# Eight small tables in one load of 4 KB rows, and row vectors loaded once and copied by GpSimd

**Trace summary.** How to read it: one execution, slowest core, us unless ns; L and a number is a source line. 1 busy time by engine, 2 the same in 40 slices (tenths; PEclk the granted TensorE clock), 3 DMA queues, 4 the chain that set the end, 5 groups by cost and what they waited for, 6 DMA issues and landing times.

```text
span 1559.9 us, 14083 instructions; the slowest of 8 cores (1550.2 to 1559.9 us)
## 1 busy us (share of the span) xinstructions
PE 1212.2 (78%) x5510; PEld 843.1 (54%) x5510; DVE 1186.9 (76%) x853; ACT 979.9 (63%) x773; POOL 27.2 (2%) x47
## 2 busy tenths in 40 slices
PE   1699886799987898877766677998878777767765
PEld 1588654477654666555444344686545444544443
DVE  2556978776788877777777779866988777877777
ACT  2443756665676666766666645765767767766664
POOL 1000110000000000000000000000000000000000
PEclk8799888999998999999999988999989999999998
DMA  9555499997999999999999999997999999999995
GB/s 297 172 191 172 161 298 338 340 341 243 307 338 339 333 343 329 345 336 338 345 335 343 337 330 319 342 341 254 330 339 337 345 334 342 341 338 346 336 339 189
DMA packets 68100, 484.39 MB, mean 311 GB/s; under 512 B 8425, under 2 KB 8740, under 8 KB 10318
## 3 DMA queue, kind: packets, MB, share of 16 engines
q1 hardware_dynamic: 63936, 463.01, 87.3%
q0 software_dynamic: 3040, 19.68, 4.2%
q10 hardware_dynamic: 1060, 0.82, 0.2%
HBM read 481.53 MB, written 1.95 MB: 310 GB/s over the span
## 4 chain that ended last, share of the span: by engine, by line
DMA 39%; PE 31%; DVE 20%; ACT 7%; issue 2%; ACTq 0%; DVEq 0%
DMA RAW<-in_w_layer 34%; DVE WLOW L1009 15%; PE ps L376 8%; PE ps L377 7%; ACT WHIGH L710 7%; PE ps L392 3%; DMA BAND<-in_band 3%; PE ps L641 2%; PE ps L619 2%; DMA RAW<-in_w_memory 1%; PE ps L452 1%; DMA RAW<-in_w_first 1%; PE ps L453 1%; PE ps L454 1%; PE ps L434 1%
## 5 line engine op out<-in xcount | busy, mean ns | idle before, releaser
L1009 DVE TENSOR_TENSOR WLOW<-RAW,WHIGH 128x2048 fp32r<-128x2048 f32 x438 | 998.7, 2296 | 237.6 <-ACT WHIGH L710 235.9
L710 ACT ACTIVATE WHIGH<-RAW 128x2048 fp32r<-128x2048 f32 x438 | 828.0, 1908 | 275.4 <-DMA RAW<-in_w_layer 223.5
L376 PE MATMUL ps<-WHIGH,QS 128*104 128x512 f32 x720 | 306.4, 426 | 91.5 <-DVE WLOW L1009 82.2
L376 PE MATMUL ps<-WHIGH,HS 128*104 128x512 f32 x512 | 213.2, 416 | 112.2 <-DVE WLOW L1009 109.2
L377 PE MATMUL ps<-WLOW,QS 128*104 128x512 f32 x720 | 292.7, 407 | 0.0
L376 PEld LDWEIGHTS ps<-WHIGH,QS 128*104 128x104 f32 x720 | 125.9, 175 | 177.6 <-DVE WLOW L1009 94.9
L377 PE MATMUL ps<-WLOW,HS 128*104 128x512 f32 x512 | 203.4, 397 | 0.0
L376 PEld LDWEIGHTS ps<-WHIGH,HS 128*104 128x104 f32 x512 | 86.8, 170 | 193.7 <-DVE WLOW L1009 156.3
L376 PE MATMUL ps<-WHIGH,XS 128*104 128x512 f32 x304 | 131.0, 431 | 30.9 <-DVE WLOW L1009 26.9
L377 PEld LDWEIGHTS ps<-WLOW,QS 128*104 128x104 f32 x720 | 126.3, 175 | 38.8
L377 PE MATMUL ps<-WLOW,XS 128*104 128x512 f32 x304 | 126.0, 415 | 0.0
(11 more groups left out here) (194 smaller groups left out, 879.1 us busy)
## 6 DMA issues: line engine op xcount, KB each, us to landing
RAW<-in_w_layer SPq DMA_DIRECT2D x320, 1024.0 KB, 21.0
RAW<-in_w_memory SPq DMA_DIRECT2D x64, 1024.0 KB, 14.8
RAW<-in_w_first SPq DMA_DIRECT2D x43, 1024.0 KB, 9.4
RAW<-in_w_mem_out SPq DMA_DIRECT2D x8, 1024.0 KB, 20.2
MEM_V<-in_mem_v POOLq DMA_DIRECT2D x2, 2048.0 KB, 20.4
MEM_KT<-in_mem_kt POOLq DMA_DIRECT2D x2, 2048.0 KB, 12.4
RAW<-in_w_pool SPq DMA_DIRECT2D x4, 1024.0 KB, 21.2
GB<-in_ln_g POOLq DMA_DIRECT2D x6, 416.0 KB, 8.3
```

Of the source, the lines that this page charges most:

```text
L376: MM(out, x, high[:, cols], start=(j == 0 and kk == 0), stop=False)
L710: A(WHIGH[:, n % HIGH_SLOTS, 0:width], RAW[:, raw_slot(c1), 0:width], ACT.Copy).then_inc(chunk_high, 1)
L1009: V.tensor_tensor(WLOW[:, raw_slot(c1), 0:width], RAW[:, raw_slot(c1), 0:width], WHIGH[:, n % HIGH_SLOTS, 0:width].bitcast(f32), ALU.subtr ...
```

**Old kernel.**

| what | value |
|---|---|
| time, median of 3 runs | 1561.46 us (1558.33 to 1561.72) |
| profiled execution, span of the slowest core | 1559.9 us |
| spans of the 8 cores | 1550.2 to 1559.9 us |
| busy: TensorE, VectorE, ScalarE, GpSimd | 78%, 76%, 63%, 2% |
| moved by DMA | 484.39 MB, 311 GB/s over the span |
| packets of the queue of the table loads | 1060, 0.82 MB |
| the eight tables together | 380 KB |
| own rows X: two loads, issue to landing | 9.5 and 11.0 us |
| first use of X by VectorE | at 222.3 us |
| one GpSimd multiply of 128 x 2080 | 4.61 us |

**Task.**

```python
def layer_norm(x, g, b):
    mu = jnp.mean(x, -1, keepdims=True)
    var = jnp.mean(jnp.square(x - mu), -1, keepdims=True)
    return (x - mu) * lax.rsqrt(var + LN_EPS) * g + b

def trunk(x, t_past, mem_k, mem_v, conv_buf, h0, ckv_past, kpe_past, pool_buf, W):
    for l in range(2):                  # D_MODEL = 2048, hidden 8192
        if l % 2 == 0:                  # RG-LRU and latent attention, with rms_norm(c_q, q_norm_g)
            mix, ... = rec_attn_mixer(x, ..., W['q_norm_g'][0], ...)
        else:                           # pooling over 2, 4, 8, 16 frames, times pool_scale
            mix, pb = pool_mixer(x, pos, pool_buf[0], W['pool_w'][0], W['pool_scale'][0])
        x = layer_norm(DN_ALPHA * x + mix, W['ln_g'][l, 0], W['ln_b'][l, 0])
        x = layer_norm(DN_ALPHA * x + cross_attention(x, mem_k[l], mem_v[l], ...), W['ln_g'][l, 1], W['ln_b'][l, 1])
        x = layer_norm(DN_ALPHA * x + sq_relu_mlp(x, ...), W['ln_g'][l, 2], W['ln_b'][l, 2])
```

**Change tried.** Host code packs the eight tables into one array of 128 rows of 1024 words, which one load brings in; the tiles become parts of it. Gains, offsets, the query norm's gain and the pool scale are loaded as one row into partition 0, and GpSimd then copies the row to 52 partitions with partition_broadcast, for layer norms in eight pieces of 512 columns. The gain and the offset of a norm are one row of 4096 in memory.

```diff
@@ -133,6 +133,9 @@
 C_CONVW, C_CONVB, C_GA, C_GX, C_LAM, C_H0, C_KVG, C_KEEP, C_STATE = 0, 32, 40, 48, 56, 64, 72, 74, 75
 C_PARAMS = C_STATE + LT * PAD
 
+TABLE_WORDS = 1024
+TABLE_AT = {"ident": 0, "sums": 128, "band": 184, "cos_own": 392, "sin_own": 424, "params": 456, "mask": 568, "swap": 960}
+
 
 def build(nc, a, o):
     f32, f32r = mybir.dt.float32, mybir.dt.float32r
@@ -166,14 +169,16 @@
     X = at("X", [P, D], "X", 0)
     GB = at("GB", [P, 2, D], "GB", 0)
     Y = at("Y", [P, 4, 512], "Y", 0)
-    ID = at("ID", [P, P], "CONST", 0)
-    SUM = at("SUM", [P, OWN], "CONST", 512)
-    BAND = at("BAND", [P, 4, OWN], "CONST", 736)
-    COS_OWN = at("COS_OWN", [P, 32], "CONST", 1568)
-    SIN_OWN = at("SIN_OWN", [P, 32], "CONST", 1696)
-    PRM = at("PRM", [P, C_PARAMS], "CONST", 1824)
-    MASK = at("MASK", [P, KEYS], "CONST", 2272)
-    SWAP = at("SWAP", [P, ROPE], "CONST", 3840)
+    TABLES = at("TABLES", [P, TABLE_WORDS], "CONST", 0)
+    table = lambda name, n: TABLES[:, TABLE_AT[name]:TABLE_AT[name] + n]
+    ID = table("ident", P)
+    SUM = table("sums", OWN)
+    BAND = table("band", 4 * OWN).rearrange("p (g n) -> p g n", g=4)
+    COS_OWN = table("cos_own", 32)
+    SIN_OWN = table("sin_own", 32)
+    PRM = table("params", C_PARAMS)
+    MASK = table("mask", KEYS)
+    SWAP = table("swap", ROPE)
     ONES = at("ONES", [P, P], "CONST", 4096)
     SMALL = at("SMALL", [P, 256], "SMALL", 0)
     STATS, MOMENTS = SMALL[:, 0:24].rearrange("p (q n) -> p q n", q=4), SMALL[:, 24:26]
@@ -512,7 +517,7 @@
             window_product("ckv", i)
         window_product("kpe", 0)
         pe.wait_ge(sem("own_low"), 1)
-        pe.wait_ge(sem("tables_in"), 16 * 8)
+        pe.wait_ge(sem("tables_in"), 16)
         run_tile("cq", 0, latent_sums)
         window_product("u", 0)
         fold_tile("cq", 0)
@@ -693,10 +698,7 @@
         A = nc.scalar.activation
         state = {"split": 0}
 
-        for dst, src in ((ID[:, :], "ident"), (SUM[0:PAIR, :], "sums"), (PRM[:, :], "params"), (MASK[0:PAIR, :], "mask"),
-                         (SWAP[0:ROPE, :], "swap"), (COS_OWN[0:OWN, :], "cos_own"), (SIN_OWN[0:OWN, :], "sin_own"),
-                         (BAND[0:OWN + PBUF, :, :], "band")):
-            act.dma_start(dst, a[src]).then_inc(sem("tables_in"), 16)
+        act.dma_start(TABLES[:, :], a["tables"]).then_inc(sem("tables_in"), 16)
 
         def ahead(c, room=HIGH_SLOTS):
 
@@ -922,7 +924,9 @@
         pool.wait_ge(sem("own_low"), 1)
         for dst, src in ((RESET[:, :], "reset"), (COS_W[0:ROPE, :], "cos_window"), (SIN_W[0:ROPE, :], "sin_window")):
             G.dma_start(dst, a[src]).then_inc(sem("window_tables"), 16)
-        G.dma_start(CQ_G[0:OWN, :], a["q_norm_g"].broadcast_to([OWN, QL])).then_inc(sem("cq_g_in"), 16)
+        G.dma_start(CQ_G[0:1, :], a["q_norm_g"]).then_inc(sem("cq_g_row_in"), 16)
+        pool.wait_ge(sem("cq_g_row_in"), 16)
+        G.partition_broadcast(CQ_G[0:OWN, :], CQ_G[0:1, :], OWN).then_inc(sem("cq_g_in"), 1)
         pool.wait_ge(post_ready, post["uq", 2] + 1)
         G.dma_start(GATE_W[:, :, :], a["w_gates"].rearrange("p (g n) -> p g n", g=2 * LT)).then_inc(sem("gate_w_in"), 16)
 
@@ -947,8 +951,12 @@
         def gains(ln):
 
             n = LNS.index(ln)
-            for m, src in enumerate((a["ln_g"], a["ln_b"])):
-                G.dma_start(GB[0:OWN, m, :], src[n:n + 1, :].broadcast_to([OWN, D])).then_inc(sem("gains_in"), 16)
+            G.dma_start(GB[0:1, :, :], a["ln_gb"][n:n + 1]).then_inc(sem("gain_row_in"), 16)
+            pool.wait_ge(sem("gain_row_in"), 16 * (n + 1))
+            for m in range(2):
+                for q in range(4):
+                    cols = slice(512 * q, 512 * q + 512)
+                    G.partition_broadcast(GB[0:OWN, m, cols], GB[0:1, m, cols], OWN).then_inc(sem("gains_in"), 1)
 
         def normalised(ln):
 
@@ -977,7 +985,11 @@
             G.dma_start(MEM_RAW[:, :, :], a["mem_t"][:, 4 * q:4 * q + 4, :]).then_inc(sem("mem_in"), 16)
         pool.wait_ge(sem("mem_out"), 1)
         G.dma_start(o["mem_out"], MEM_OUT[:, :, :, :]).then_inc(sem("stored"), 16)
-        G.dma_start(POOL_SCALE[0:OWN, :], a["pool_scale"].broadcast_to([OWN, D])).then_inc(sem("pool_scale_in"), 16)
+        G.dma_start(POOL_SCALE[0:1, :], a["pool_scale"]).then_inc(sem("pool_scale_row_in"), 16)
+        pool.wait_ge(sem("pool_scale_row_in"), 16)
+        for q in range(4):
+            cols = slice(512 * q, 512 * q + 512)
+            G.partition_broadcast(POOL_SCALE[0:OWN, cols], POOL_SCALE[0:1, cols], OWN).then_inc(sem("pool_scale_in"), 1)
         normalised("ln02")
         G.dma_start(o["pool_out"], X[OWN - PBUF:OWN, :]).then_inc(sem("pool_stored"), 16)
         gains("ln10")
@@ -1064,7 +1076,7 @@
             V.bn_aggr(MOMENTS[0:OWN, :], SMALL[0:OWN, 0:24]).then_inc(sem("ln_var"), 1)
             k = LNS.index(ln)
             dve.wait_ge(sem("ln_var"), k + 1)
-            dve.wait_ge(sem("gains_in"), 32 * (k + 1))
+            dve.wait_ge(sem("gains_in"), 8 * (k + 1))
             x = lambda q: X[0:OWN, 512 * q:512 * q + 512]
             gb = lambda m, q: GB[0:OWN, m, 512 * q:512 * q + 512]
             seen = {}
@@ -1121,7 +1133,7 @@
         dve.wait_ge(sem("own_high"), 1)
         sub(XS[:, :, OWN:PAIR], XW_RAW[:, :, OFF:W], XS[:, :, 0:OWN]).then_inc(sem("own_low"), 1)
 
-        dve.wait_ge(sem("tables_in"), 16 * 8)
+        dve.wait_ge(sem("tables_in"), 16)
         lam = PRM[:, C_LAM:C_LAM + LT]
         V.scalar_tensor_tensor(out=soft(0), in0=lam, scalar=-1.0, in1=lam, op0=ALU.mult, op1=ALU.max
                                ).then_inc(sem("softplus_abs"), 1)
@@ -1177,7 +1189,7 @@
         dve.wait_ge(post_ready, p + 1)
         V.tensor_copy(CQ[0:OWN, :], ps[0:OWN, post_bank(p), :]).then_inc(post_used, 1)
         convolution(0)
-        dve.wait_ge(sem("cq_g_in"), 16)
+        dve.wait_ge(sem("cq_g_in"), 1)
         dve.wait_ge(sem("cq_root"), 1)
         chain(V.reciprocal(SQ_ROOT[0:OWN], SQ_ROOT[0:OWN]))
         V.scalar_tensor_tensor(out=CQ[0:OWN, :], in0=CQ[0:OWN, :], scalar=SQ_ROOT[0:OWN], in1=CQ_G[0:OWN, :], op0=ALU.mult,
@@ -1295,7 +1307,7 @@
                 for g in range(4):
                     low(post["band", g])
 
-                residual("pool", "ln10", scaled=True, inputs=[("pool_scale_in", 16), ("pool_stored", 16)])
+                residual("pool", "ln10", scaled=True, inputs=[("pool_scale_in", 4), ("pool_stored", 16)])
             layer_transposed(f"wq{l}", 4, low)
 
             def transposed_queries(p):
@@ -1471,7 +1483,16 @@
         k, mv = ((v["cache_mem_k"][l, 0], v["cache_mem_v"][l, 0]) if sample else (v["mem_prompt"][0],) * 2)
         c[f"mem_kt{l}"] = by_feature(k)
         c[f"mem_v{l}"] = mv.reshape(2, P, D).transpose(1, 0, 2)
-    return {n: np.ascontiguousarray(x) for n, x in (c | position_tables(core, end)).items()}
+    c |= position_tables(core, end)
+    swap = np.zeros((ROPE, ROPE), np.float32)
+    swap[np.arange(ROPE), np.arange(ROPE) ^ (ROPE // 2)] = 1.0
+    parts = {"ident": np.eye(P, dtype=np.float32), "sums": np.concatenate([np.eye(OWN, dtype=np.float32)] * 2), "swap": swap}
+    parts |= {n: c.pop(n) for n in ("band", "cos_own", "sin_own", "params", "mask")}
+    c["tables"] = np.zeros((P, TABLE_WORDS), np.float32)
+    for n, x in parts.items():
+        x = x.reshape(len(x), -1)
+        c["tables"][:len(x), TABLE_AT[n]:TABLE_AT[n] + x.shape[1]] = x
+    return {n: np.ascontiguousarray(x) for n, x in c.items()}
 
 
 def kernel(**inputs):
@@ -1480,11 +1501,9 @@
 
     v = {n: np.asarray(x) for n, x in inputs.items()}
     shared = weight_arrays(v)
-    swap = np.zeros((ROPE, ROPE), np.float32)
-    swap[np.arange(ROPE), np.arange(ROPE) ^ (ROPE // 2)] = 1.0
-    shared |= {"mem_t": np.ascontiguousarray(by_feature(v["mem_prompt"][0])), "ident": np.eye(P, dtype=np.float32),
-               "sums": np.concatenate([np.eye(OWN, dtype=np.float32)] * 2), "swap": swap,
-               "ln_g": v["ln_g"].reshape(-1, D), "ln_b": v["ln_b"].reshape(-1, D), "q_norm_g": v["q_norm_g"],
+    shared |= {"mem_t": np.ascontiguousarray(by_feature(v["mem_prompt"][0])),
+               "ln_gb": np.ascontiguousarray(np.stack([v["ln_g"].reshape(-1, D), v["ln_b"].reshape(-1, D)], 1)),
+               "q_norm_g": v["q_norm_g"],
                "pool_scale": v["pool_scale"]}
     eye = np.eye(D, dtype=np.float32)
     prompt = {f"w_memory{l}": memory_weights(v["xa_wk"][l], v["xa_wv"][l]) for l in range(DEPTH)}
```

**Forecast.** Engines waiting for one another bound the first 200 us, DMA engines the time from about 230 us at about 340 GB/s. 1561.5 - 23 (early wait) - 10 (saved bytes) + 3 (late X) = 1531 us, range 1518 to 1546.

**Effect.** The edit saved 1.4% of the run time.

The changed kernel takes 1541.05 us (median of 4 runs), the kernel before 1560.45 us (4 runs): a ratio of 0.986 with a 95% interval of 0.9822 to 0.9898. The profiled execution has a span of 1538.9 us on its slowest core (core 5).

A forecast was written before the change was run, and what follows sets the result against it.

The forecast's parts named there:

- The early wait, 23 us: First 200 us: tables land about when VectorE is ready, TensorE gets back its 23 us wait, whole schedule moves forward.
- fewer and larger pieces: Table load at the start: one 512 KB load in 4 KB rows lands well before VectorE is ready at 21.8 us, or shortly after.
- The saved bytes, 10 us: From about 230 us, DMA engines bound: eleven wide gain loads (4.7 MB) gone, 13.8 us at most at 340 GB/s, 10 counted.
- The late X, 3 us: First norm: X load issued at 208 us behind eight broadcasts of about 1.5 us; some 3 us spare, cost about 3 us.
- The other side: A broadcast takes about 8 us, X and pooling gains come over 50 us late together: about 1580 us; chance of slower 0.04.

**Why the prediction was right in its direction and 10 us too low.**

**The main cause.** In the kernel before, VectorE stood 25.4 us for eight small tables, because one of them, the band table, has 67 rows. Its 67 rows went over a single DMA engine (a load leaves one 4-byte completion write for each engine that it ran on; the eight loads have 101 of them, and 116 once this table has 80 rows, fifteen more): the 67 packets started one every 0.4 us, over 26.3 us. Padding that table to 80 rows, and nothing else, took the kernel from 1554.4 to 1531.1 us (ratio 0.983, 0.9783 to 0.9878) and left a wait of 0.9 us; one load of 128 rows in place of the eight does the same, with a ratio of 0.9866 when it is done alone. Cutting that new load into 67 and 61 rows brought the wait back at 32.7 us, and one run of it took 1578.6 us.

**The early wait, 23 us: right in place and size, with a wrong reason.** The prediction took TensorE's wait from the profile and held that the whole schedule moves with it, since the DMA engines have slack in the first 200 us. The first store of GpSimd came 24.8 us earlier on average. It was right that the tables would land before VectorE asks for them. The reason given, fewer and larger pieces, was not the main cause: with 1024 rows of 512 bytes, more than the kernel before had in all, VectorE waited 6.0 us only. That the packed array has 128 rows, a number that goes over 16 engines, was luck as far as the prediction goes: the same large pieces in loads of 67 and 61 rows made the wait longer than before. The profile had offered a hint: the band table is the last of the tables, and the chain has a step of 40.82 us for its 54.4 KB.

**The saved bytes, 10 us, against which only 3 us were set: this step failed.** The prediction counted the bytes at the rate of the stretch and put the whole cost of the copies at the late load of X. The worth of the bytes was about right: with constants for the norms' gains and offsets, so without their loads and copies, the kernel takes 12.2 us less than with wide loads. The cost of the copies is the term that was sized wrong, at 3 us instead of about as much as the bytes bring: with rows and copies alone, and the eight table loads as before, the time doesn't change (ratio 1.001, 0.9989 to 1.0031). What was seen of that cost: the operation with which VectorE splits a weight chunk took 2.74 us instead of 2.29 beside the copies, 9.2 us more over the whole run, on an engine that all the weights pass; and GpSimd held back two loads. How the cost divides between the two isn't settled: with both loads issued ahead of the copies the ratio was 0.983 against 0.986, about 5 us, within the intervals.

**The late X, 3 us: right in kind, too small, and not the only one.** The prediction let the copies ahead of the load of the own rows X use up its spare time. Eight copies of 1.5 us each were estimated, and 12.0 us (core 5) and 12.7 us (core 7) were measured. What was missed are the 8.09 us ahead of the first copy after the row had landed (core 7), whose cause stays open, and so the load of X was waited for 9.2 us. By the end of the next attention scores most of that had been made up: the cores' shift against the kernel before was 15.1 us at the first norm and 22.9 us at the end of the scores, probably since the weights' loads went on during the wait (the DMA engines were 99% busy from 190 to 210 us on core 7). The third norm's copies delayed a second load, the memory rows, by 4.9 us of waiting on ScalarE; the prediction didn't look there, although it stands directly behind the gains in GpSimd's order.

**The other side** (a broadcast of 8 us, 1580 us) did not come: a copy took 1.8 us on average. The 1541 us lie within the range of 1518 to 1546 us by its width: they are what the prediction's own sum gives once the byte saving comes to nothing.

**What to carry to other kernels.**

Look at the row count of every small load that something waits for: 67 rows ran on one DMA engine and took 26.3 us, 80 rows 7.6 us, and counting the 4-byte completion writes in the packet records shows how many engines a load had. Before an in-order queue gets waits and work of its own, list the loads behind it and their first uses. When an idle engine takes over copies, weigh what they slow down on the other engines (here VectorE's splits, from 2.29 to 2.74 us), not only its own idle time.

**What the runs showed of the hardware that was not expected.**

- A load of 67 rows from ScalarE's queue ran on one DMA engine, loads of 52 and 104 rows on 13: 101 completion writes for eight loads, 116 once the 67 rows were 80, two for loads of 67 and 61 rows.
- A GpSimd copy of one row of 512 values to 52 partitions took 0.79 to 3.05 us, 1.52 us in the median (core 5), and VectorE's splits of a chunk, which have both inputs in the on-chip memory, took 2.74 us beside it instead of 2.29 us. Where the copies ran beside more of VectorE's work, with the load of X moved ahead of them, single copies took up to 7.39 us and the splits beside those took no longer. The first copy of the first norm began 8.09 us after its row had landed (core 7), that of the second norm 2.2 us after the row's issue (core 5).
- A wait of 9.2 us in a stretch that the DMA engines bound was mostly made up: of 24.8 us of shift, 15.1 were left at the first norm and 22.9 about 120 us later.
